# The ends of two expert stages: down weights by row, an earlier overflow branch, a scatter by stream

### What is the reference?

```python
xc = xc + mc[2] * oc                                  # mixer, gated residual
hc = modulate(rms_norm(xc, norm2_g[l]), mc[3], mc[4])
xc = xc + mc[5] * hier_moe(hc, ...)                   # experts, gated residual; the same for xs
...
def hier_moe(h, w_group, b_group, w_expert, b_expert, w_gate, w_up, w_down):
    g_prob = softmax(xf @ w_group + b_group); p_grp, g_idx = top_k(g_prob, 1)
    e_logit = (xf @ w_expert + b_expert) of the chosen group
    e_w, e_idx = top_k(softmax(e_logit), 2); e_w = e_w / sum(e_w) * p_grp
    act = silu(einsum('td,edf->tef', x, w_gate)) * einsum('td,edf->tef', x, w_up)
    y = einsum('tef,efd->td', act * combine, w_down)   # w_down: 32 x 256 x 1024
...
y_prompt, y_sample = rms_norm(xc, final_norm_g), rms_norm(xs, final_norm_g)
```

### What does the change do?

There are five edits. In the last step of each layer a slot holds one row of each pair of rows of the down weights, for four experts (four loads of 512 KB), and TensorE uses it for both halves of the output before it needs the other slot. The overflow branch comes ahead of the last step on all engines. The last scatter signals after each stream, and VectorE waits for each of them. The router's constant sums of layer 1 are computed in steps 7 and 8 of layer 0, one stream in each, where VectorE copies them and weighs the router's matrix too. The sample output is stored in two halves, the second one by ScalarE's queue.

```diff
+SHIFT_AT = (NSTEP - 3, NSTEP - 2)
+def split_down(item):
+    return item[2] == len(LAPS) - 1 and item[3] >= 4
-PARTS = [2 if item[0] == "moe" else 1 for item in STREAM]
+PARTS = [(4 if split_down(item) else 2) if item[0] == "moe" else 1 for item in STREAM]
...
+            def down_rows(l, e, j):
+                w = A["moe_w_down"][l].rearrange("e (p j) n -> p e (j n)", p=P)
+                return w[:, bass.ds(e, 1), D * j:D * j + D]
...
+                    if lap == len(LAPS) - 1:
+                        sp.wait_ge(count_ready, l + 1)
+                        most = sp.value_load(CNT[0:1, 0:1], min_val=0, max_val=S * P)
+                        with sp.If(most > 0):
...
+                        if split_down(STREAM[n]):
+                            for u in range(4):
+                                at = SLOT // 4 * u
+                                sp.dma_start(ring[:, SLOT_OF[n], at:at + SLOT // 4].rearrange("p (a b) -> p a b", a=1),
+                                             down_rows(l, ids[u], j - 4)).then_inc(landed[SLOT_OF[n]], 16)
+                            n += 1
+                            continue
...
-            sp.dma_start(O["y_sample"][0], normed[:, 1, :]).then_inc(y_out, 16)
-            sp.wait_ge(y_out, 32)
+            sp.dma_start(O["y_sample"][0][:, 0:BANK], normed[:, 1, 0:BANK]).then_inc(y_out, 16)
+            sp.wait_ge(y_out, 48)
...
+                def down_rows(half, j, place):
+                    for e in range(4):
+                        a = SLOT // 4 * e + BANK * half
+                        mm = matmul(PS[32 * e:32 * e + 32, 4 + half, :], ACTT[:, j, 32 * e:32 * e + 32],
+                                    ring[:, place, a:a + BANK], j == 0, j == 1)
+                    return mm
...
-                def scatter(par):
-                    for s in range(S):
+                def scatter(par, streams=range(S)):
+                    for s in streams:
...
+                    if l == 0 and i in SHIFT_AT:
+                        logit_shift(1, SHIFT_AT.index(i), 4)
...
+                    if last:
+                        for j in range(2):
+                            arrived(pe, items[2][j])
+                            for half in range(2):
+                                mm = down_rows(half, j, sl[2][j])
+                                if j and not half:
+                                    mm.then_inc(down0_done, 1)
+                            mm.then_inc(used, 1)
+                        return
...
                 for i in range(NSTEP):
+                    if i == NSTEP - 1:
+                        rest()
                     step(i)
...
-                scatter((NSTEP - 1) % 2)
...
-                matmul(PS[:, 3, 0:SUB], zero, const[0:1, 0:SUB], False, True).then_inc(branch_done, 1)
+                for s in range(S):
+                    scatter((NSTEP - 1) % 2, streams=[s]).then_inc(moe_done, 1)
             moe(0)
-            logit_shift(1, 4)
...
             def moe_end(n):
-                dve.wait_ge(branch_done, n // 2 + 1)
                 dve.wait_ge(gate_in, 32 * (n + 1))
+                dve.wait_ge(moe_done, 2 * (n // 2) + 1)
                 residual(n, 0)
+                dve.wait_ge(moe_done, 2 * (n // 2) + 2)
                 residual(n, 1, half_way=lambda: inverse_std(n + 1, 0))
...
+                for cols in ([slice(0, D)], [slice(0, BANK), slice(BANK, D)])[s]:
+                    V.scalar_tensor_tensor(out=normed[:, s, cols], in0=X[:, s, cols], scalar=rstd[:, s:s + 1],
+                                           in1=gain[:, cols], op0=ALU.mult, op1=ALU.mult).then_inc(y_ready, 1)
```

More of the change, by code:

```diff
@@ L327, in backbone @@
         a_step = sem("a_step")
-        branch_done = sem("branch_done")
+        moe_done = sem("moe_done")
         in_free_a = sem("in_free_a")
@@ L519, in _ @@
                         sp.wait_ge(order_ready, 2 * l + 1)
+                    if lap == len(LAPS) - 1:
+                        sp.wait_ge(count_ready, l + 1)
+                        most = sp.value_load(CNT[0:1, 0:1], min_val=0, max_val=S * P)
+                        with sp.If(most > 0):
+                            ov = OV[l]
+                            sp.wait_ge(used, AT[("moe", l, lap, 0)])
+                            with sp.Fori(0, REST_ROUNDS) as r:
+                                with sp.Fori(0, NPAIR) as p:
+                                    for m in range(3):
+                                        sp.wait_ge(ov["used"], (r * NPAIR + p) * 3 + 1)
+                                        src = expert_source(l, m, p)
+                                        dst = ring[:, m, :].rearrange("p (a b) -> p a b", b=src.shape[2])
+                                        sp.dma_start(dst, src).then_inc(ov[f"in{m}"], 16)
+                            sp.wait_ge(ov["used"], REST_ROUNDS * NPAIR * 3 + 1)
                     ids = [v if how == "expert" else
@@ L531, in _ @@
                         n += 1
[L533 to L545, removed]
             sp.wait_ge(y_ready, 1)
@@ L621, in _ @@
             spread(SHIFT, 0, 3, norm_in)
-            pool.wait_ge(router_ready, 2)
+            pool.wait_ge(router_ready, 3)
             router_weights(1)
@@ L694, in logit_shift @@
                 pe.wait_ge(cols_ready, 4 * l + 4)
-                for s in range(S):
[L696 to L700, removed]
+                at = PS[:, bank, 64 * s:64 * s + NG + NE]
+                for k in range(KT):
+                    matmul(at, bcast(COLS[:, l, COL_OF[3], s, k:k + 1], [P, P]), RW[:, k, :], k == 0, False)
+                matmul(at, cst("ones")[0:1, :], rbias[:, l, :], False, True).then_inc(lshift_done, 1)
             def logits(l, s, halves):
@@ L929, in _ @@
             pe.wait_ge(mod_ready, 2 + len(MOD_LATE))
-            logit_shift(0, 5)
+            for s in range(S):
+                logit_shift(0, s, 5)
             pe.wait_ge(mix_ready, 4)
@@ L1020, in step @@
                     gate_or_up(1, sl[1], par).then_inc(used, len(sl[1]))
+                    if l == 0 and i in SHIFT_AT:
+                        pe.wait_ge(router_ready, 5 + SHIFT_AT.index(i))
                     if not last:
@@ L1038, in step, with rest @@
                     down(1, sl[2]).then_inc(used, len(sl[2]))
+                def rest():
+                    pe.wait_ge(count_ready, l + 1)
+                    most = pe.value_load(CNT[0:1, 0:1], min_val=0, max_val=S * P)
+                    with pe.If(most > 0):
+                        t = NSTEP * l + NSTEP - 1
+                        pe.wait_ge(xg0_ready, t + 1)
+                        pe.wait_ge(xg1_ready, t + 1)
+                        pe.wait_ge(wselt_ready, t + 1)
+                        pe.wait_ge(yg0_ready, t)
+                        pe.wait_ge(yg1_ready, t)
+                        matmul(PS[:, 0, :], zero, const[0:1, 0:BANK], False, False).then_inc(ov["used"], 1)
+                        matmul(PS[:, 1, :], zero, const[0:1, 0:BANK], False, False).then_inc(ov["scat"], 1)
+                        with pe.Fori(0, REST_ROUNDS) as r:
+                            with pe.Fori(0, NPAIR) as p:
+                                t = r * NPAIR + p
+                                pe.wait_ge(ov["sel"], t * 8 + 8)
+                                pe.wait_ge(ov["yg"], t * 2 + 1)
+                                scatter(0)
+                                gather(0, 0)
+                                gather(1, 0)
+                                turn_select(0).then_inc(ov["gath"], 1)
+                                pe.wait_ge(ov["xg"], t * 3 + 3)
+                                pe.wait_ge(ov["in0"], t * 16 + 16)
+                                gate_or_up(0, [0], 0).then_inc(ov["used"], 1)
+                                pe.wait_ge(ov["in1"], t * 16 + 16)
+                                gate_or_up(1, [1], 0).then_inc(ov["used"], 1)
+                                pe.wait_ge(ov["act"], t + 1)
+                                turn_act().then_inc(ov["turn"], 1)
+                                pe.wait_ge(ov["actt"], t + 1)
+                                pe.wait_ge(ov["in2"], t * 16 + 16)
+                                down(0, [2])
+                                down(1, [2]).then_inc(ov["used"], 1)
+                                matmul(PS[:, 1, :], zero, const[0:1, 0:BANK], False, False).then_inc(ov["scat"], 1)
+                        pe.wait_ge(ov["xg"], REST_ROUNDS * NPAIR * 3)
+                        pe.wait_ge(ov["yg"], REST_ROUNDS * NPAIR * 2 + 1)
                 def gather_stream(half, s):
@@ L1418, in step, with rest @@
                     A_(YG[:, 1, :], PS[:, 5, :], COPY).then_inc(yg1_ready, 1)
+                def rest():
+                    act.wait_ge(count_ready, l + 1)
+                    most = act.value_load(CNT[0:1, 0:1], min_val=0, max_val=S * P)
+                    with act.If(most > 0):
+                        A_(small[:, 152:153], EPS_COL, COPY).then_inc(ov["yg"], 1)
```

(80 more changed lines are left out.)

65 lines of the change are left out of this document (7 added, 58 removed).

### What does the profiler show before the change?

The page is one execution under the profiler, slowest core; times in us unless marked ns, Lnnn a source line. Parts: engine busy times, 40 slices in busy tenths (PEclk is TensorE's granted clock), DMA queues, the critical chain, the costliest instruction groups (busy, mean ns, idle before and its releaser), DMA issues.

```text
span 1093.6 us, 14223 instructions
## 1 busy us (share of the span) xinstructions
PE 958.8 (88%) x6039; PEld 543.0 (50%) x6039; DVE 266.4 (24%) x697; ACT 196.6 (18%) x363; POOL 40.8 (4%) x74
## 2 busy tenths in 40 slices
PE   1799999989899998676699999999998999987763
PEld 0585555574566564443444444444445665644431
DVE  1110235640731212100213212223007321221002
ACT  3111121250211010000222022344102110100001
POOL 3000000111000000000000010000100000000000
PEclk9899999988799999888789999999997999998887
DMA  9999829995298999999964444124942979999991
GB/s 322 402 360 358 308 88 367 410 412 203 77 389 323 422 416 420 422 420 421 388 226 153 154 153 163 68 77 167 408 155 82 411 316 423 416 421 421 421 421 55
DMA packets 72119, 329.19 MB, mean 301 GB/s; under 512 B 5724, under 2 KB 6100, under 8 KB 47220
## 3 DMA queue, kind: packets, MB, share of 16 engines
q1 hardware_dynamic: 66228, 310.56, 71.3%
q0 software_dynamic: 5360, 16.49, 4.3%
q10 hardware_dynamic: 464, 1.18, 0.3%
HBM read 322.11 MB, written 6.09 MB: 300 GB/s over the span
## 4 chain that ended last, share of the span: by engine, by line
PE 73%; DMA 20%; DVE 3%; ACT 2%; issue 1%; SPq 1%; DVEq 0%; ACTq 0%
PE PS L648 70%; DMA ring<-in_moe_w_down 17%; DMA ring<-in_mod_w 3%; SPq L529 1%; PE PS L686 1%; ACT HT L1234 0%; PE PS L1164 0%; PE PS L964 0%; PE PS L969 0%; DVE X L1603 0%; PE PS L781 0%; ACT scratch L1227 0%; ACT scratch L1522 0%; DVE scratch L1812 0%; DVE scratch L1815 0%
## 5 line engine op out<-in xcount | busy, mean ns | idle before, releaser
L648 PE MATMUL PS<-ring,scratch 128*32 128x256 f32 (+4 forms) x2592 | 307.9, 485 | 63.5 <-DMA ring<-in_moe_w_gate 32.9
L648 PE MATMUL PS<-ring,HT 128*128 128x512 f32 x576 | 255.4, 600 | 2.5 <-ACT HT L1234 1.7
L648 PEld LDWEIGHTS PS<-ring,scratch 128*32 128x32 f32 (+2 forms) x2592 | 146.6, 132 | 220.4 <-issue 184.7
L648 PEld LDWEIGHTS PS<-ring,HT 128*128 128x128 f32 x576 | 109.4, 192 | 134.8 <-issue 130.5
L648 PE MATMUL PS<-scratch 128*128 128x512 f32 (+3 forms) x504 | 124.6, 431 | 4.4 <-issue 1.5
L648 PE MATMUL PS<-scratch,H 128*128 128x128 f32 x640 | 86.4, 292 | 6.9 <-DVE scratch L1943 6.9
L648 PEld LDWEIGHTS PS<-scratch 128*128 128x128 f32 (+2 forms) x504 | 59.9, 183 | 62.6 <-issue 56.1
L648 PEld LDWEIGHTS PS<-scratch,H 128*128 128x128 f32 x640 | 80.7, 205 | 14.4 <-issue 14.3
L2004 DVE TENSOR_TENSOR scratch<-PS,scratch 128x256 f32<-128x256 f32 x20 | 8.5, 425 | 276.9 <-ACT scratch L1409 276.9
L648 PE MATMUL PS<-ring,cpad 128*32 128x256 f32 x768 | 47.8, 402 | 16.6 <-DMA ring<-in_mod_w 16.6
L1409 ACT ACTIVATE scratch<-PS 128x256 f32<-128x256 f32 x20 | 7.7, 384 | 255.0 <-PE PS L648 255.0
(11 more groups left out here) (283 smaller groups left out, 656.7 us busy)
## 6 DMA issues: line engine op xcount, KB each, us to landing
ring<-in_moe_w_up SPq DMA_DIRECT2D x64, 1024.0 KB, 14.3
ring<-in_moe_w_down SPq DMA_DIRECT2D x64, 1024.0 KB, 14.4
ring<-in_moe_w_gate SPq DMA_DIRECT2D x56, 1024.0 KB, 15.1
ring<-in_mod_w SPq DMA_DIRECT2D x24, 2048.0 KB, 15.9
ring<-in_odd_w_in SPq DMA_DIRECT2D x12, 2048.0 KB, 13.7
ring<-in_even_w_in SPq DMA_DIRECT2D x7, 2048.0 KB, 16.2
ring<-in_odd_w_out SPq DMA_DIRECT2D x4, 2048.0 KB, 7.7
ring<-in_even_w_out SPq DMA_DIRECT2D x2, 2048.0 KB, 21.9
```

The costliest lines, as they stand in the source:

```text
L648: return nc.tensor.matmul(out, lhsT, rhs, start=start, stop=stop, skip_group_check=True, **kw)
```

### How fast was the old version?

| what | value |
|---|---|
| median of 3 runs | 1094.12 us (1092.83 to 1096.31) |
| profiled execution | 1095.51 us, span in its profile 1093.6 us |
| TensorE busy | 958.8 us (88%) |
| VectorE / ScalarE busy | 266.4 us (24%) / 196.6 us (18%) |
| DMA | 329.19 MB, mean 301 GB/s; 416 to 422 GB/s in most slices of the expert stages |
| granted TensorE clock, mean | 0.932 |
| last scatter of layer 0 / layer 1 starts | 531.26 / 1076.90 us |

### What happened to the run time?

Faster: a run takes 1.1% less time than it did.

The changed kernel takes 1082.12 us (median of 4 runs, 1079.48 to 1083.68) where the kernel before took 1093.47 us (median of 4 runs). The ratio is 0.9893 with a 95% interval of 0.9871 to 0.9915, so by the ratio it is about 11.7 us faster, 9.3 to 14.1 us by the interval (the two medians are 11.4 us apart). The forecast was 1078.0 us (1073.5 to 1082.5). The profiled execution took 1079.48 us, the fastest of its four; its span is 1077.5 us against 1093.6 us. That pair of profiles is 16.1 us apart, more than the medians are, because the faster of one kernel's executions is set beside one of the slower of the other's.

A forecast was written before the change was run, and what follows sets the result against it. The weight stream bounds each expert stage's end until the last load lands, then the tensor engine's down product. Savings of 8.8, 1.9, 5.5 and 0.5 us sum to 16.7, less half a microsecond for the clock: 1078.0 us (1073.5 to 1082.5).

The forecast's parts named there:

- Half of the down product ahead of the last landing: End of both expert stages: first 2 MB land some 5 us earlier, leaving 3.05 and 3.30 us of product behind the landing.
- Half a scatter in 1.84 us: End of both expert stages: half of the scatter, 1.84 us, frees stream 0 for the residual, instead of the full scatter.
- a slow scatter: Uncertain clock at both stage ends: the earlier scatter may run slow, costing 1.8 us a stage; half a microsecond taken off.
- The stop of 3.5 us ahead of the residual: First stage end: the residual began 3.9 us after the scatter ended, behind the overflow branch; counted within 8.8 us saved.
- The sums no longer hold TensorE, 1.9 us: Behind the first stage: router's sums held the tensor engine until 546.24, normed stream 0 ready at 544.32; 1.9 us saved.
- The second stage, 5.5 us: End of the second expert stage: residual at 1075.45 against 1080.94, saving 5.5 us.
- The halved output store, 0.5 us: Kernel end: last output store halved, an estimated 0.5 us for the shorter transfer; the final pass of 2.48 us stays.
- Nothing charged for the branch and the sums in the late steps: Late steps: the branch's stop and moved sums fall where the tensor engine waits for weights, so no cost.
- the rival, a stalled last step and slower loads of 4 KB rows: Last step: moved branch stalls loads or engines, 4 KB rows load slower; ends at 1098 us, chance 0.02 for slower.

### Why was the prediction right in its direction and too large in its sum?

The forecast was a gain of 16 us, and about 11.7 us were measured. The main cause of the gain is that work and waits left the path from the last weights' landing to the residual at the end of each expert stage: that path fell from 14.47 to 7.59 us in the first stage and from 11.39 to 7.00 us in the second, and with 1.87 us at the turn behind the first stage this is 13.1 us of the profiles. The prediction's terms for the same work add up to 16.7 us. The other 3.0 us by which the two profiles differ (16.1 us) lie outside these paths, 2.3 us of them ahead of anything that the change touches, so it is luck that this one pair is as far apart as the forecast said. Of the edits undone one at a time, the signal after each stream is the only one whose loss stands clear of the runs: with one signal behind the whole scatter the kernel took 1087.80 us. With the row split undone it took 1083.55 us and with the sums put back 1079.51 us, and the runs show neither as a loss against the changed kernel's 1082.12 us. With the branch put back at the end, and the signal with it, it took 1087.69 us, no more than with the signal alone given up, so the early branch shows no gain of its own beyond allowing that signal.

**Half of the down product ahead of the last landing: right.** The prediction left 3.05 and 3.30 us of the product behind the landing; it was 2.99 and 2.39 us, where the whole product had taken 6.10 and 6.59. The first rows were done 2.6 us before the last ones landed. With this part alone in the old kernel the two paths were 3.66 and 4.66 us shorter, in the second stage with the clock at its upper level.

**Half a scatter in 1.84 us: wrong, and the mis-sized term.** It took 3.76 us in both stages, 3.8 us too much in sum. The scatter of both streams had taken 3.67 us before, because the long, slow down product ran ahead of it and the clock had come back (granted 1.00). In the changed kernel TensorE idles 2.6 us for the second slot, the granted clock is 0.62 over the second rows and 0.50 over the first half of the scatter, and the scatter comes early enough to pay for it. With three spare matmuls in that wait the clock stayed at 1.00, the same half of the scatter took 1.97 us and the path 4.75 us in both stages. That the half was slow from the clock is shown by this; that the wait is what lowers the clock rests on counts. In the timelines of all ten profiles, the 32 matmuls of a down product took 3.64 us (3.67 in the prediction) behind each of 29 waits of 0.31 to 1.88 us; behind 28 waits of 2.04 to 2.92 us they took 5.34 us in 15 cases and 3.64 us in 13; and behind all eleven waits of 3.21 to 4.95 us they took 5.34 to 6.59 us. Behind the ten waits of 2.44 to 2.83 us for the second slot the scatter was slow five times. With the row split undone the product was slow (6.03 us) and the scatter fast, so the split brought only 1.3 and 1.6 us on top of the rest. The prediction saw this risk: it priced a slow scatter at 1.8 us a stage but took off only half a microsecond for it. The Trainium skill, "TensorE: Matmul & The Clock Gate", section "HAM oscillation — how this bites in real kernels", says that a wait for a DMA between bursts of matmuls, when it is long enough, sends the array back to its slow rate. The slow products behind all eleven waits of 3.21 to 4.95 us agree. The 0.50 behind the 2.62 us wait shows that a shorter one can do it, though not always: the kernel with the scatter signalled once waited 2.83 and 2.48 us and its scatter took the fast 3.67 us.

**The stop of 3.5 us ahead of the residual: the size was right, the owner was not.** The prediction put it down to the overflow branch. With the branch put back at the end but the sums moved, TensorE had no idle time ahead of the matmul behind the branch. With only the sums moved it was gone too (path 10.78 us in place of 14.47), and with the sums behind the branch it was there in two profiles of the kernel before (3.50 and 3.45 us). Of the second stages, which have no sums behind them, one shows a small gap too (0.47 us). From the start of the scatter to the matmul behind the branch it is 7.17 us in such a kernel, whether the scatter takes 3.67 us or, with the row split alone, 6.09 us; with only the sums moved it is 3.60 us, the scatter itself. A load of instructions stands 4.4 to 4.9 us behind the start of the scatter in every kernel with the branch at the end, and so inside the 7.17 us. The Trainium skill, "Runtime: NRT & Kernel Launch", section "Instruction fetch mechanics", says that a taken branch to code outside the fetched window must wait for a fetch of it by DMA. The instruction load in the stretch of 7.17 us agrees, but it does not decide: with the branch at the end and the sums moved, the same load stood ahead of the matmul too, and that matmul was not held up. So what the stop consists of stays open, and so does whether it is the sums or only the length of the code that moved with them. The change removes the stop twice over: the earlier branch or the moved sums would each be enough, as the kernel with the branch early and the sums put back has no gap either.

**The sums no longer hold TensorE, 1.9 us: right in the profile, not as a part of its own.** The turn came 5.50 us behind the residual, not 7.37. But put back behind the quicker stage end, they cost only 1.25 us there, since without the stop ahead of them they ran at a granted clock of 0.81 and took 5.3 us, where they had taken 7.5 us at 0.58; that kernel took 1079.51 us, no more than the changed one. So in the old kernel alone their move is worth 5.6 us (stop and hold, 3.69 + 1.88), and beside the other edits next to nothing.

**The second stage, 5.5 us: 4.39 us**, with the scatter 1.9 us over and the second rows 0.9 us under their terms. **The halved output store, 0.5 us: wrong.** From the residual to the end it is 12.71 us, 12.66 before, and from the last store's issue to the end of the span 3.07 us (1077.5 - 1074.43) in place of 3.15 (1093.6 - 1090.45): so halving it gained nothing. Its two halves are issued 0.67 us apart (1073.76 and 1074.43 us) and are under way together, so the rows do not tell whether the time depends on the size.

**Nothing charged for the branch and the sums in the late steps: right.** TensorE waited 6.45 us for the gate weights of the last step behind the branch (4.62 before), and the last landings still came 30.2 and 30.0 us apart from those of the step before (29.9 and 30.3 before). So the rival, a stalled last step and slower loads of 4 KB rows, did not come about.

### What carries over to other kernels?

When a burst of matmuls is moved ahead of or behind a short wait, take the clock of each burst behind that wait from rows. Price the burst that comes next as well, because a gain in the first can be paid back by the second. When an edit moves code around a branch, look for a fixed time from the last work ahead of the branch to the first instruction behind it. And test each part of a combined change alone and from the whole: here the moved sums and the row split, each alone in the old kernel, shortened the paths by 5.6 and 8.3 us, together more than the 13.1 us of the whole, but undone from the whole they cost only 1.25 and 2.9 us.

### What did the runs show of the hardware that was not expected?

- Behind a wait of about 2.6 us the following matmuls ran at the full or at the lower rate, with nothing in the rows that tells which. Ten such waits in the profiles lasted 2.44 to 2.83 us; behind five the whole scatter took 5.56 to 6.16 us, behind the other five 3.67 us, and the longest wait was among the fast ones. Both filled waits were followed by the full rate.
- The same spread of the clock shows elsewhere. In the profile with the branch put back at the end, the stretch from the dense run to the second landing was 520.27 us (514.0 to 515.8 in seven of the nine others), and the router of the second layer was one place. Timelines of the changed kernel (810 to 841 us):

```profile
818.70 1.98 PE L670 MATMUL PS<-RWG,HT 128*128 128x36 f32 x16 [0.69 <-ACT HT L1324]
...
820.61 4.27 PE L670 MATMUL PS<-const 1*128 1x512 f32 x8
```

and of that kernel (816 to 852 us):

```profile
824.49 3.63 PE L670 MATMUL PS<-RWG,HT 128*128 128x36 f32 x16 [0.69 <-ACT HT L1315]
...
828.04 7.19 PE L670 MATMUL PS<-const 1*128 1x512 f32 x8
```

  The same matmuls take 3.63 and 7.19 us, at a granted clock of 0.50, in place of 1.98 and 4.27 us at 1.00 and 0.86. The ten runs of that kernel lie between 1079.07 and 1093.07 us, so a part worth one or two microseconds is read from the rows, not from a median of four. That the clock makes this spread is likely but not shown.
- In the first stage, the first matmul behind a branch that skips its body stood 7.12 to 7.17 us behind the start of the scatter ahead of it in the three profiles in which the router's sums came next in the code. In the two in which they did not, it stood right behind the scatter (3.60 and 5.87 us).
